# Hybrid attention and state-space layer on eight cores: a decay tile, a third u buffer and the tables of block 3 are placed elsewhere in SBUF, and two weight panels are loaded later

## The chip, the cores and the metric

The kernel runs on all eight cores of one Trainium2 chip. Each core computes the output of 64 of the 512 tokens; nothing is exchanged between the cores, so each of them also computes what it needs of all tokens. The metric is the device time of one launch, in microseconds (us), of the slowest core. Lower is better.

Five engines run at the same time on a core and meet only at semaphores: TensorE (PE in the profile, its weight loads PEld), VectorE (DVE), ScalarE (ACT), GpSimd (POOL) and SyncE (SP), whose queue here only issues DMAs. Every engine takes its own instructions strictly in the order of the program.

## What is computed

The layer is cut here to what matters for the change. `h` is the modulated norm of the latent tokens, `hc` that of the 256 context tokens; `u` is one part of the input projection, 512 wide, in 32 groups of 16 channels with 64 complex states each.

```python
def s5_states(u, p, init_f, init_b):                # u: tokens x 512
    for sfx, init, reverse in (("f", init_f, False), ("b", init_b, True)):
        lam_bar = jnp.exp(lam * dt)
        b_bar = ((lam_bar - 1.0) / lam)[..., None] * bmat
        bu = jnp.einsum("gnc,bsgc->bsgn", b_bar, ug)
        _, xs = lax.associative_scan(_ssm_combine, (a, bu), reverse=reverse, axis=1)
def s5_readout(u, xs_f, xs_b, p):                    # y = d_skip * u + C_f x_f + C_b x_b

a_l = latent_attention(q_l, k_l, v_l, k_c, v_c) @ p["w_o_attn"]   # weight panels "wo"
s_l = ssm_glu(s5_readout(u, xs_f, xs_b, p), p["w_glu"])           # "glu"
x = x + g1 * merge_branches(a_l, s_l, gl, p["w_out"])             # "gate", "wout"
x = x + g2 * conv_ffn(modulate(rmsnorm(x, p["norm2_g"]), sh2, sc2), p)   # "up", "down"
```

## The kernel before, in words

**Weights.** All weights pass through SBUF as 84 panels of 1 MB (a few are smaller) in the order of the list `STREAM`: mod1, ckv, kr, u, mod2, cq, ukv, uq, 8 gate, 2 wo, 4 glu, 4 wout, 22 up, 11 down. A panel takes 8 KB of each partition. Early panels go round through six slots, `ring[0]` to `ring[5]` at 0, 8, 16, 24, 32 and 40 KB; from the gates on only slots 0 to 2. From panel `N_LATE` on (in the kernel before: glu 0) they go round through a longer list, `LATE_TURN`, of slots that other tiles give back: `LATE` has the address of each and the semaphore count at which its earlier tenant is done, `LATE_RING` the same for the six early slots. In the kernel before the two wo panels are early panels, in slots 0 and 2, and slot 1 is left out for them.

**Who loads.** SP issues every panel with `load(n)`, which first waits until the former tenant of the slot is done. Between the loads SP carries two jobs of the state model: `ustage`, the tokens of u brought back from DRAM, and for each block b the Toeplitz tile `TTm[b % 2]`, which goes out to DRAM as `Kf` (after `kf_ready`) and comes back in eight strided DMAs. As SP takes its instructions in order, a load written behind such a job waits for it too. In the kernel before glu 0 is loaded behind the TTm job of block 2, and glu 1 and all that follow behind that of block 3.

**The state model.** The 32 groups are worked in four blocks b of eight groups. Tokens are taken in chunks of 8, so there are 96 chunks. For a block:
- ACT orders u (`group_order`), PE turns it (`turn_u(b, 0)`, `turn_u(b, 1)`), ACT copies it out of PSUM to `U_[b % 3]` and `Ub` (`chunks_of_u`);
- POOL (DVE for block 1) makes the tables `CP_[b]` (`cp_table`) and `BP_[b]` (`bp_table`); PE turns BP (`turn_bp`), ACT copies it back as `Win_[b]` (`windows`);
- ACT makes the diagonal blocks `bbd` (`diagonal_blocks`), PE the chunk kernels (`kernels_of_chunks`), DVE copies those to `Kf` (`chunk_kernels`);
- PE multiplies (`products_of_u`, counted by `v_mm`), DVE turns the result by the table E (4 tensor_tensor from PSUM), runs two scans with the tile `decay_[b % 2]`, multiplies back and writes `SBD` (4 instructions, `state_ready` goes up by 4);
- PE makes the outputs of the block (`outputs(b)`, counted by `y_mm`) and DVE turns them (`turn_outputs(b)`, L1385).

The order is written out by hand on each engine. On PE it is, for b = 0 to 3: turn_u(b+1, both), kernels_of_chunks(b+1), outputs(b-1), turn_bp(b+1), products_of_u(b+1); then wo, outputs(3), glu, wout, up, down. On DVE the loop over b is: four instructions from PSUM, `turn_outputs(b-1)`, `chunk_kernels(b+1)`, the two sums, two scans, products, SBD. On ACT it is, for b = 0 to 2: diagonal_blocks(b+1), chunks_of_u(b+1, 0), window_outputs(b-2), chunks_of_u(b+1, 1), group_order(b+2), windows(b+1), decays(b+1).

**Where the change bites.** Two of ACT's steps wait for a place in SBUF and not for data. `decay_[1]` lies at 177.25 KB, in the part of the table E that DVE reads until block 0 is finished, and `U_[2]` at 180.25 KB in the same table:

```python
                    act.wait_ge(state_ready, 4 * max(b - 1, 1))     # decays(b), b >= 1
                if d == 0 and b == 2:
                    act.wait_ge(state_ready, 4)                     # chunks_of_u(2, 0)
```

On POOL the tables of block 3 are begun after `pool.wait_ge(o_mm, H)`, since `CP_[3]` at 151.5 KB and `BP_[3]` at 138 KB lie where attention has its keys and values.

## Time and profile before

| | |
|---|---|
| time, median of 3 runs | 452.95 us (452.12 to 454.46) |
| time of the profiled execution | 453.24 us |
| its spans, cores 0 to 7 | 448.8, 448.0, 451.2, 447.0, 450.3, 449.8, 451.4, 449.4 us |
| mean granted clock, cores 0 to 7 | 0.958, 0.954, 0.947, 0.954, 0.947, 0.958, 0.947, 0.958 |
| busy on core 6 (span 451.4 us) | PE 366.6, DVE 291.9, POOL 221.6, ACT 163.7 us |
| moved by DMA | 97.34 MB |

The profile is of core 6, the slowest. All times in the rows below are microseconds from the start of that core's span unless a row says another core. The profiled execution took 1.84 us more than its span, and 0.29 us more than the median of the runs.

### The profile page before, as it was taken

The page shows a single profiled execution, that of the slowest core. Times are in us where ns is not written, and L with a number is a line of the kernel's source. Part 1 is how long each engine was busy: PE and PEld are TensorE (multiplying, and loading weights), DVE is VectorE, ACT ScalarE, POOL GpSimd, SP SyncE. Part 2 cuts the span into 40 slices and gives each one's busy share as a digit, 9 for nine tenths or more (in the row PEclk, how much of TensorE's full clock was granted, in tenths as well). Part 3 has the DMA queues.
Part 4 walks back from the last instruction along what each step waited for, and adds up shares of the span by engine and source line. Part 5 has one row for each costly group of instructions (what it writes and reads, how often), then busy time and mean ns, then how long its engine had stood idle before and what let it go on. Part 6 is the DMA issues. An engine that isn't in the chain of part 4 may idle for free.

```text
span 451.4 us, 6761 instructions; the slowest of 8 cores (447.0 to 451.4 us)
## 1 busy us (share of the span) xinstructions
PE 366.6 (81%) x2487; PEld 243.0 (54%) x2487; DVE 291.9 (65%) x644; ACT 163.7 (36%) x365; POOL 221.6 (49%) x258
## 2 busy tenths in 40 slices
PE   0148799999882499989986729869997999999995
PEld 0036577544350145656575628835365878888731
DVE  6740463998899999942675985996325466666511
ACT  2565401410120133123566435312233475566310
POOL 1193099999999997999989970101000000000000
PEclk9999889999997599989999958989999899999999
DMA  7999969999994006631900321589999999999400
GB/s 207 320 347 279 327 139 327 323 321 317 289 289 163 1 0 229 213 118 24 280 25 1 71 46 26 148 215 336 338 346 343 341 340 333 319 337 343 178 1 23
DMA packets 22979, 97.34 MB, mean 216 GB/s; under 512 B 3584, under 2 KB 9568, under 8 KB 12962
## 3 DMA queue, kind: packets, MB, share of 16 engines
q1 hardware_dynamic: 22002, 95.20, 66.2%
q10 hardware_dynamic: 944, 1.70, 1.0%
q8 instruction: 20, 0.33, 0.3%
q14 instruction: 13, 0.11, 0.1%
HBM read 94.57 MB, written 2.33 MB: 215 GB/s over the span
## 4 chain that ended last, share of the span: by engine, by line
PE 41%; DVE 10%; issue 4%; ACT 2%; DVEq 0%; ACTq 0%
PE ps L1551 26%; PE ps L1937 4%; PE ps L1727 2%; DVE W L1431 2%; PE ps L1918 2%; DVE W L1086 2%; PE ps L1777 2%; DVE SBD L1086 1%; PE ps L1716 1%; DVE tmpB L1086 1%; DVE tmpA L1086 1%; PE ps L1863 1%; PE ps L1736 1%; PE ps L1836 1%; PE ps L1822 1%
## 5 line engine op out<-in xcount | busy, mean ns | idle before, releaser
L1192 DVE SCALAR_TENSOR_TENSOR ring<-ring,c_row 128x1024 f32<-128x1024 f32 x32 | 49.6, 1569 | 14.4 <-DMA ring<-in_panels 13.8
L1094 DVE SCALAR_TENSOR_TENSOR cv<-ps,VEC,cv 128x64 f32<-128x64 f32 x88 | 23.0, 282 | 32.2 <-ACT cv L1057 30.6
L1551 PE MATMUL ps<-ring,h2T 128*67 128x256 f32 x176 | 41.9, 381 | 0.3 <-DVE ring_lo L482 0.3
L1551 PE MATMUL ps<-ring,xnT 128*128 128x512 f32 x96 | 41.5, 592 | 0.0
L1551 PE MATMUL ps<-ring,hoT 128*66 128x256 f32 (+1 forms) x160 | 35.5, 381 | 2.5 <-DMA ring<-in_panels 2.5
L1551 PE MATMUL ps<-ring,ckv 128*128 128x512 f32 x48 | 23.6, 650 | 16.0 <-DVE V L1090 15.2
L1551 PE MATMUL ps<-up_hi,h2T_hi 128*67 128x256 f32 x88 | 29.2, 332 | 2.9 <-DVE ring_lo L482 2.9
L1593 PE MATMUL ps<-ring,cs 128*32 128x256 f32 x128 | 10.3, 447 | 25.3 <-DMA ring<-in_panels 24.5
L1551 PEld LDWEIGHTS ps<-ring,hoT 128*66 128x66 f32 x160 | 22.7, 143 | 14.8 <-issue 4.0
L1551 PEld LDWEIGHTS ps<-ring,xnT 128*128 128x128 f32 x96 | 18.2, 190 | 22.1 <-issue 22.0
L1551 PEld LDWEIGHTS ps<-ring,h2T 128*67 128x67 f32 x176 | 23.0, 140 | 10.7 <-ACT Usb L1048 0.4
L638 POOL TENSOR_TENSOR pt<-E,zp 128x512 f32<-128x512 f32 (+5 forms) x28 | 28.2, 1006 | 0.0
L1645 PE MATMUL ps<-kvw,xnT 128*128 128x288 f32 x96 | 26.3, 440 | 1.6 <-DVE xnT L1091 1.6
L482 DVE TENSOR_TENSOR ring_lo<-ring,up_hi 128x1024 fp32r<-128x1024 f32 x22 | 26.6, 1218 | 0.0
L1551 PEld LDWEIGHTS ps<-ring,ckv 128*128 128x128 f32 x48 | 9.8, 210 | 28.6 <-DVE V L1090 17.0
L1551 PE MATMUL ps<-ring_lo,h2T_hi 128*67 128x256 f32 x88 | 25.1, 285 | 0.0
L1551 PE MATMUL ps<-up_hi,h2T_lo 128*67 128x256 f32 x88 | 25.1, 285 | 0.0
L763 POOL TENSOR_TENSOR gdiag<-ident,modb 128x1024 f32<-128x1024 f32 x2 | 3.8, 1902 | 42.0 <-PE ps L1863 25.0
L1645 PEld LDWEIGHTS ps<-kvw,xnT 128*128 128x128 f32 x96 | 19.9, 209 | 7.5 <-issue 1.6
L638 POOL TENSOR_TENSOR E<-E,zp 128x512 f32<-128x512 f32 (+5 forms) x28 | 22.5, 805 | 2.2
L1048 ACT ACTIVATE Usb<-ps,row_scale 67x256 f32<-67x256 f32 x22 | 10.3, 469 | 35.8 <-PE ps L1551 35.8
L476 ACT ACTIVATE up_hi<-ring 128x1024 fp32r<-128x1024 f32 x22 | 23.1, 1049 | 0.0
(272 smaller groups left out, 867.0 us busy)
## 6 DMA issues: line engine op xcount, KB each, us to landing
ring<-in_panels SPq DMA_DIRECT2D x78, 1024.0 KB, 17.3
xall<-in_x SPq DMA_DIRECT2D x1, 2048.0 KB, 14.7
TTm<-kf_scratch SPq DMA_DIRECT2D x32, 64.0 KB, 2.7
u_scratch<-ust ACTq DMA_DIRECT2D x6, 256.0 KB, 9.2
ring<-in_panels SPq DMA_DIRECT2D x2, 768.0 KB, 11.3
ustage<-u_scratch SPq DMA_DIRECT2D x8, 192.0 KB, 4.6
ring<-in_panels SPq DMA_DIRECT2D x2, 576.0 KB, 10.4
xall<-in_ctx SPq DMA_DIRECT2D x1, 1024.0 KB, 18.8
```

Source lines behind the costliest of these rows:

```text
L476: act.activation(up_hi[f % 4][:, :], ring[SLOT[n]][:, PW // 2:], ACT.Copy).then_inc(up_hi_ready, 1)
L482: dve.tensor_tensor(ring_lo[SLOT[n]][:, PW // 2:], ring[SLOT[n]][:, PW // 2:], up_hi[f % 4][:, :].bitcast(F32), ALU.subtract).then_inc(up_ ...
L638: ch(pool.tensor_tensor(o_, x_.to_broadcast(shape), y_.to_broadcast(shape), ALU.mult))
L1048: act.activation(Usb[f % 3][:, :], own_bank("up", f)[0:ROWS + 1, 0:256], ACT.Identity, scale=row_scale[:, 0:1]).then_inc(up_read, 1)
L1086: return V_.tensor_tensor(o_, x_, y_, op)
L1094: return V_.scalar_tensor_tensor(out=o_, in0=x_, scalar=s, in1=y_, op0=op0, op1=op1)
L1192: ins = V_.scalar_tensor_tensor(out=w[:, i, :] if last else vjunk[:, :], in0=w[:, i, :], scalar=1.0, in1=c_[:, :], op0=ALU.mult, op1=ALU.m ...
L1431: ch(V_.tensor_tensor_scan(w, decays, w, 0.0, ALU.mult, ALU.add))
L1551: ins = pe.matmul(out_, w_, x_, start=(first and i == 0), stop=(last and i == len(wx) - 1))
L1593: ins = pe.matmul(bank[6 + p % 2][g:g + 32, 0:256], cs[:, k, :], w[:, k, :], start=k < 4, stop=k >= 4)
L1645: ins = pe.matmul(bank[t][:, 0:KVL + ROPE], xnT[:, k, P * t:P * t + P], kvw[:, k, :], start=k == 0, stop=k == KD - 1)
L1937: ins = pe.matmul(bank[4][OWN * half:OWN * half + OWN, :], actT[:, k, :], w[:, kk, 512 * half:512 * half + 512], start=k == 0, stop=k == K ...
```

## The change

- `decay_[1]` moves from 177.25 to 12 KB (slot 1) and `U_[2]` from 180.25 to 142 KB. `decays(b)` now waits for `decay_ready` 3b and, only for b of 2 and more, for `state_ready` 4b-4; for block 1 no wait on the state is left. The wait of `chunks_of_u(2, 0)` is dropped.
- `TTm[0]` moves from 11.125 to 138 KB, `U_[1]`, `Pm1` and `PT1` by 0.9 to 1 KB.
- `CP_[3]` moves from 151.5 to 0 KB and `BP_[3]`/`Win_[3]` from 138 to 16 KB. POOL waits for the last early panels in slots 0, 1 and 2 and no longer for `o_mm` H.
- `N_LATE` is now wo 0. The wo panels leave slots 0 and 2: wo 0 goes to a new slot at 151.5 KB (free at `v_mm` 1, used once), wo 1 to 197.375 KB. SP issues wo 0, wo 1 and glu 0 behind the TTm jobs of blocks 1, 2 and 3, and glu 1 and all others after that. `ustage` is issued behind the last early load rather than ahead of wo 0.
- Some slots get another count or place in the turn: 181.25 KB is free at `state_ready` 8 (before `y_mm` 3), 138 KB at `y_mm` 3 (before `v_mm` 4), slot 2 at `v_mm` 4, slot 0 at `y_mm` 4. `LATE_TURN` has 16 slots before and after.

```diff
--- before.py
+++ after.py
@@ -59,16 +59,16 @@
 OWN_STAGES = ("cq", "uq", "gate", "glu", "wo", "wout", "up", "down")
 
 RING, RING_MID = 6, 3
-N_CQ, N_MID, N_LATE = STREAM.index("cq") + 2, STREAM.index("gate") + 2, STREAM.index("glu")
-
-LATE = ((197.375, "v_mm", 2), (113, "y_mm", 2), (122, "u_group", 3 * NB), (130, "u_group", 3 * NB), (97, "v_mm", 3),
-        (181.25, "y_mm", 3), (168, "bp_T", 16), (138, "v_mm", 4), (189.375, "y_mm", 4), (105, "yown_ready", 2))
-LATE_RING = {1: ("y_mm", 4), 3: ("state_ready", 16), 4: ("state_ready", 16), 5: ("state_ready", 16)}
+N_CQ, N_MID, N_LATE = STREAM.index("cq") + 2, STREAM.index("gate") + 2, STREAM.index("wo")
+
+LATE = ((151.5, "v_mm", 1), (197.375, "v_mm", 2), (113, "y_mm", 2), (122, "u_group", 3 * NB), (130, "u_group", 3 * NB),
+        (97, "v_mm", 3), (181.25, "state_ready", 8), (168, "bp_T", 16), (138, "y_mm", 3), (189.375, "y_mm", 4), (105, "yown_ready", 2))
+LATE_RING = {0: ("y_mm", 4), 1: ("y_mm", 4), 2: ("v_mm", 4), 3: ("state_ready", 16), 4: ("state_ready", 16), 5: ("state_ready", 16)}
 SMALL, WIDE = RING, RING + 1
 LATE_SLOTS = range(WIDE + 1, WIDE + 1 + len(LATE))
 N_SLOTS = WIDE + 1 + len(LATE)
 
-LATE_TURN = list(LATE_SLOTS)[:8] + [0, 2, 3, 4, 5, 1] + list(LATE_SLOTS)[8:]
+LATE_TURN = list(LATE_SLOTS)[1:9] + [2, 3, 4, 5, 0, 1] + list(LATE_SLOTS)[9:]
 
 GIVEN_BACK = (("mod1", 8), ("mod2", 16), ("u", 2), ("cq", 2), ("ukv", 1), ("uq", 2), ("gate", 8), ("wo", 2))
 
@@ -84,8 +84,6 @@
         n_of.setdefault(stage, []).append(n)
         slots = [SMALL] if stage == "kr" else [WIDE] if stage == "ckv" else list(range(RING if n < N_CQ else RING - 1 if n < N_MID else RING_MID))
 
-        if n >= STREAM.index("wo"):
-            slots.remove(1)
 
         def release(i):
             if i not in last:
@@ -93,7 +91,7 @@
             stage = STREAM[last[i]]
             return back.index((stage, n_of[stage].index(last[i])))
 
-        s = LATE_TURN[(n - N_LATE) % len(LATE_TURN)] if n >= N_LATE else min(slots, key=release)
+        s = LATE_SLOTS[0] if n == N_LATE else LATE_TURN[(n - N_LATE - 1) % len(LATE_TURN)] if n > N_LATE else min(slots, key=release)
         slot.append(s)
         before.append(last.get(s))
         count[s] = count.get(s, 0) + 1
@@ -315,11 +313,11 @@
         dtmp = at("dtmp", 108.5, [P, PB * 9 * GC])
         btmp = at("btmp", 155, [P, PB * 8 * GC])
         EE = [at(f"E{h}", kb, [P, 2, 2, 8, NK]) for h, kb in enumerate((177.25, 24))]
-        BP_kb = (189.375, 197.375, 97, 138)
+        BP_kb = (189.375, 197.375, 97, 16)
         BP_ = [at(f"BP{b}", kb, [P, 2, 2, PB, P]) for b, kb in enumerate(BP_kb)]
 
         Win_ = [at(f"Win{b}", kb, [P, 2, 2, PB, P]) for b, kb in enumerate(BP_kb)]
-        CP_kb = (67.25, 112, 36, 151.5)
+        CP_kb = (67.25, 112, 36, 0)
         CP_ = [at(f"CP{b}", kb, [P, 2, 2, PB, 9 * GC]) for b, kb in enumerate(CP_kb)]
         TMP = at("TMP", 197.375, [P, 44, 32])
         Bld = at("Bld", 202.875, [P, 2, NP, GC])
@@ -336,8 +334,8 @@
         krg = at("krg", 111, [P, NT, ROPE])
         stk2 = at("stk2", 111.75, [P, NT, H])
         kT = [at(f"kT{h}", kb, [QK, NTOK]) for h, kb in enumerate((145, 148, 151, 154, 90.75, 93.75, 87.25, 105))]
-        Pm = [at("Pm0", 108, [ROWS, NTOK]), at("Pm1", 8, [ROWS, NTOK])]
-        PT = [at("PT0", 157, [P, NT, ROWS]), at("PT1", 11, [P, NT, ROWS])]
+        Pm = [at("Pm0", 108, [ROWS, NTOK]), at("Pm1", 9, [ROWS, NTOK])]
+        PT = [at("PT0", 157, [P, NT, ROWS]), at("PT1", 12, [P, NT, ROWS])]
         otok = at("otok", 165, [ROWS, H * VD])
 
 
@@ -346,10 +344,10 @@
         utok_b = [at(f"utok_b{i}", kb, [NK, GB // 2 * L * GC]) for i, kb in enumerate((45.5, 65.25))]
         W = at("W", 87.25, [P, 2, 2, PB, NK])
         Ub = at("Ub", 93.375, [P, GB, NK])
-        U_ = [at(f"U{i}", kb, [P, GB, NK]) for i, kb in enumerate((147.125, 8, 180.25))]
-        TTm = [at(f"TTm{i}", kb, [P, GB, P]) for i, kb in enumerate((11.125, 189.375))]
+        U_ = [at(f"U{i}", kb, [P, GB, NK]) for i, kb in enumerate((147.125, 9, 142))]
+        TTm = [at(f"TTm{i}", kb, [P, GB, P]) for i, kb in enumerate((138, 189.375))]
         SBD = [at(f"SBD{i}", 150.1875 + 0.625 * i, [P, 2, PB, 2, WIN]) for i in range(2)]
-        decay_ = [at(f"decay{i}", kb, [P, 2, PB, NK]) for i, kb in enumerate((76.25, 177.25))]
+        decay_ = [at(f"decay{i}", kb, [P, 2, PB, NK]) for i, kb in enumerate((76.25, 12))]
         tmpA = at("tmpA", 160.5, [P, 2, PB, NK])
         tmpB = at("tmpB", 163.5, [P, 2, PB, NK])
         Kf = at("Kf", 109, [P, 15 * GC])
@@ -521,14 +519,12 @@
                     sp.dma_start(row_mask[:, :], a["row_mask"]).then_inc(consts_in, 16)
                     sp.dma_start(rope_own[:, :], a["rope_own"]).then_inc(consts_in, 16)
                     sp.dma_start(rope[:, :, :], a["rope"].rearrange("(t p) n -> p t n", p=P)).then_inc(consts_in, 16)
-                if n == N_OF["wo"][0]:
-
-                    sp.wait_ge(k_T, 2 * H)
-                    for i in range(3):
-                        sp.wait_ge(u_out[i], 16 * (NT // 3))
-                    for j in range(L):
-                        sp.dma_start(ustage[:, L - 1 - j, :], u_dram.rearrange("(k j) c -> j k c", j=L)[j]).then_inc(utok_in, 16)
                 load(n)
+            sp.wait_ge(k_T, 2 * H)
+            for i in range(3):
+                sp.wait_ge(u_out[i], 16 * (NT // 3))
+            for j in range(L):
+                sp.dma_start(ustage[:, L - 1 - j, :], u_dram.rearrange("(k j) c -> j k c", j=L)[j]).then_inc(utok_in, 16)
 
             for b in range(NB):
                 sp.wait_ge(kf_ready, b + 1)
@@ -541,9 +537,9 @@
                 for j in range(L):
                     sp.dma_start(TTm[b % 2][GC * j:GC * j + GC, :, :],
                                  kf_dram[b].rearrange("(g c) m -> c g m", c=GC)[:, :, GC * j:GC * j + P]).then_inc(tt_in[b % 2], 16)
-                if b == 2:
-                    load(N_LATE)
-            for n in range(N_LATE + 1, len(STREAM)):
+                if b >= 1:
+                    load(N_LATE + b - 1)
+            for n in range(N_LATE + 3, len(STREAM)):
                 load(n)
             sp.wait_ge(ost_ready, 1)
             sp.dma_start(out[:, 0:D // 2], ost[0:OWN, :]).then_inc(out_done, 16)
@@ -752,8 +748,10 @@
             pool.wait_ge(q_T, 2)
             cp_table(2)
 
-            pool.wait_ge(o_mm, H)
+            used(pool, last_of(0, N_LATE))
+            used(pool, last_of(1, N_LATE))
             cp_table(3)
+            used(pool, last_of(2, N_LATE))
             bp_table(3)
 
             def gate_diag(r):
@@ -900,8 +898,6 @@
             def chunks_of_u(b, d):
 
                 u_ = Ub if d else U_[b % 3]
-                if d == 0 and b == 2:
-                    act.wait_ge(state_ready, 4)
                 if d == 0 and b >= 3:
                     act.wait_ge(y_mm, b - 2)
                 for i in range(2):
@@ -949,7 +945,9 @@
                 if b == 0:
                     act.wait_ge(e_ready, 2)
                 else:
-                    act.wait_ge(state_ready, 4 * max(b - 1, 1))
+                    act.wait_ge(decay_ready, 3 * b)
+                    if b >= 2:
+                        act.wait_ge(state_ready, 4 * b - 4)
                 decay = decay_[b % 2]
                 keep = r8[:, :].rearrange("p (d m) -> p d m", d=2)[:, :, PB * b:PB * b + PB]
                 act.activation(decay[:, :, :, 0], keep, ACT.Copy, scale=0.0).then_inc(decay_ready, 1)
```

## Rows read from the trace of the kernel before

**Rows 1.** Waits, 228 to 312 us: who waited for whom: us, times, longest.

```profile
PE ps L1822 <- ACT U L909: 13.0, 3, 11.3
...
DVE yturn L1385 <- PE ps L1781: 7.6, 2, 7.3
```

**Rows 2.** Timeline of ACT: start, us, line, tiles, count, idle before and releaser.

```profile
252.01 2.06 ACT L965 ACTIVATE Win<-ps 128x512 f32<-128x512 f32 x4
265.42 0.22 ACT L955 ACTIVATE decay<-r 128x8 f32<-128x8 f32 x1 [11.34 <-DVE SBD L1086]
...
267.22 0.87 ACT L909 ACTIVATE U<-ps 128x384 f32<-128x384 f32 x2
```

**Rows 3.** Timeline of PE, blocks 1 to 3 of the state model.

```profile
248.93 2.46 PE L1551 MATMUL ps<-CP,bbd 128*32 128x128 f32 x32
...
256.01 0.88 PE L1822 MATMUL ps<-order,utok 96*128 96x96 f32 x8
...
269.68 3.86 PE L1551 MATMUL ps<-CP,bbd 128*32 128x128 f32 x29
...
276.18 1.96 PE L1796 MATMUL ps<-ident,BP 128*128 128x128 f32 x16
...
287.58 0.38 PE L1781 MATMUL ps<-TTm,U 128*10 128x128 f32 x2
...
296.94 1.20 PE L1777 MATMUL ps<-CP,SBD 128*10 128x128 f32 x32 [4.29 <-DVE SBD L1086]
...
300.02 0.67 PE L1781 MATMUL ps<-TTm,U 128*10 128x128 f32 x8
...
308.48 1.06 PE L1777 MATMUL ps<-CP,SBD 128*10 128x128 f32 x32 [0.15 <-DVE SBD L1086]
...
310.45 0.40 PE L1781 MATMUL ps<-TTm,U 128*10 128x128 f32 x8
```

**Rows 4.** Timeline of DVE, end of block 0 to block 3.

```profile
260.63 4.76 DVE L1086 TENSOR_TENSOR SBD<-tmpA,tmpB 64x80 f32<-64x80 f32 x4
...
268.02 0.95 DVE L1086 TENSOR_TENSOR W<-ps,E 128x768 f32<-128x768 f32 x1
276.29 0.45 DVE L1385 STREAM_TRANSPOSE yturn<-ps 128x256 f32<-128x256 f32 x1 [7.32 <-PE ps L1781]
...
283.80 1.04 DVE L1086 TENSOR_TENSOR SBD<-tmpA,tmpB 64x80 f32<-64x80 f32 x4
...
288.34 0.44 DVE L1385 STREAM_TRANSPOSE yturn<-ps 128x256 f32<-128x256 f32 x1
...
300.74 0.45 DVE L1385 STREAM_TRANSPOSE yturn<-ps 128x256 f32<-128x256 f32 x1 [0.27 <-PE ps L1781]
```

**Rows 5.** The same on core 0: the idle time ahead of the same instruction.

```profile
274.70 0.45 DVE L1385 STREAM_TRANSPOSE yturn<-ps 128x256 f32<-128x256 f32 x1 [6.58 <-PE ps L1781]
```

**Rows 6.** Stretches of core 6: busy us of each engine, granted clock, DMA share, GB/s.

```profile
272.00:274.00 2.00, 2.00 (x34) 1.67 (x33) 0.00 (x0) 0.67 (x2) 0.00 (x0) 0.54 0.00 0
...
300.00:302.00 2.00, 1.45 (x18) 0.52 (x7) 1.73 (x4) 0.76 (x2) 0.00 (x0) 0.71 0.94 279
...
312.60:342.80 30.20, 28.97 (x114) 14.25 (x113) 8.25 (x24) 9.24 (x20) 1.90 (x1) 1.00 1.00 342
342.80:427.00 84.20, 81.00 (x545) 66.89 (x544) 52.27 (x140) 46.84 (x107) 0.00 (x0) 0.98 0.95 323
```

**Rows 7.** Timeline of POOL: start of CP 3 and end of BP 3.

```profile
234.51 1.22 POOL L638 TENSOR_TENSOR CP<-CT,LP 128x576 f32<-128x576 f32 x1 [1.73 <-PE ps L1551]
...
267.61 1.27 POOL L665 TENSOR_TENSOR BP<-BP,pt 128x512 f32<-128x512 f32 x1
```

**Rows 8.** Timeline of SP: TTm of block 3, then the late panels.

```profile
291.82 3.63 SPq L542 DMA_DIRECT2D TTm<-kf_scratch  x8
295.50 113.80 SPq L503 DMA_DIRECT2D ring<-in_panels  x40
```

**Rows 9.** Timeline of ACT: the first use of an up panel.

```profile
333.45 1.04 ACT L476 ACTIVATE up_hi<-ring 128x1024 fp32r<-128x1024 f32 x1
```

## The prediction

> **What bounds the kernel now.** I read the views in this order: the spans of the cores, the chain of waits of core 6, the waits between 228 and 312 us, and then the timelines of the engines in that stretch, since that is where the change works.
>
> The reader is to see first that the late part of the kernel leaves nothing but TensorE: from 312.6 to 342.8 us PE is busy 28.97 of 30.2 us, from 342.8 to 427 us 81.00 of 84.2 us [rows 6]. Whatever moves the start of the glu products moves the end by as much, as long as the panels arrive in time.
>
> In the state model before it the bound is DVE. From the turn of one block's outputs to that of the next it takes 288.34 - 276.29 = 12.05 us and has no gap in between [rows 4]. There is one hole: ahead of the first turn DVE sat idle for 7.32 us, from 268.97 (268.02 + 0.95) to 276.29, waiting for PE's outputs(0) [rows 1, 4]. PE was late because it stood idle for 11.35 us itself, from 256.89 (256.01 + 0.88) on, until ACT copied u of block 2, at 267.22 to 268.09 [rows 1 to 3]. ACT was late because it had finished Win of block 1 at 254.07 (252.01 + 2.06) and then waited 11.34 us to write the decay tile of block 1, until DVE had written the last SBD of block 0, at 265.4 [rows 2, 4]. After that came, one after the other, decay, bbd, U (ACT), turn_u and the chunk kernels (PE, 3.86 us at the lower clock) and only then outputs(0). The wait is one for a place only: nothing that ACT writes there depends on block 0.
>
> **The change part by part.**
>
> *Step 1: ACT's wait goes.* With decay 1 and U 2 out of the table E, ACT goes on at 254.07. From the start of the decays to the end of the U copy it took 268.09 - 265.42 = 2.67 us [rows 2], so it would be done at 256.7; but it needs turn_u(2, 0), which ends at 256.89, so U is copied until about 257.8. The wait put in its place, for the decays of block 0, is for ACT's own writes of 10 us before and costs nothing. PE then turns the second half (0.88 us) and makes the chunk kernels (2.46 us [rows 3]), done near 261.3 to 262. Then it waits for the states of block 0, at 265.4: outputs(0) is released by DVE itself, with some 4 us to spare.
>
> *Step 2: outputs(0).* Its length is bounded by two rows. Outputs(3) took 308.48 to 310.85, 2.37 us, with PE busy before it. Outputs(2) took 296.94 to 300.69, 3.75 us, after a gap of 4.29 us and with the granted clock at its lower level [rows 3, 6]. The new gap is of the second kind (261.3 to 265.4). So outputs(0) ends between 265.4 + 2.4 = 267.8 and 265.4 + 3.75 = 269.15. DVE isn't free before 268.97. So the turn goes from 276.29 to between 269.0 and 269.25; I take 269.15, a gain of 7.15 us. The Trainium skill ("TensorE: Matmul & The Clock Gate", section "HAM oscillation — how this bites in real kernels") says that a pause of PE that is long enough sends the array back to half rate, so that the work after each such pause starts slowly. It speaks for the slow end here, and by it the gain would be 7.1, without it 7.3 us.
>
> *Step 3: what follows is rigid.* From the turn on, DVE needs 12.05 us for the block. PE's part beside it, from turn_bp(2) at 276.18 to the end of outputs(1) at 287.96 (287.58 + 0.38), is 11.78 us, so DVE had 0.38 us of slack [rows 3, 4]. After the earlier gaps the granted clock was at its lower level (0.50, 1.2 GHz) and came back to the upper (1.00, 2.4 GHz) in the stretch of 272 to 274 us, whose mean is 0.54, 4 to 6 us after PE had started again at 268.24, and in that of 300 to 302 us (0.71) after the start at 296.94 [rows 3, 6]. Counted from 265.4 that is 269.4 to 271.2, so up to 2 us of turn_bp(2) may run at the lower level. Slow work costs 57% more at most (3.86 against 2.46 us), some 0.7 us on what 2 us hold; less the slack 0 to 0.4 us remain. I take 0.15. Blocks 2 and 3, wo, outputs(3) and everything after keep their distances.
>
> *Step 4: POOL's tables of block 3 start earlier.* POOL ended CP 2 at 232.78 (234.51 - 1.73) and waited 1.73 us for attention [rows 7]. The panels that it waits for now, the gates, were used before attention began. So its work ends 1.7 us earlier, at about 267.2 instead of 268.88. Its tables are not needed before turn_bp(3), so as such this gives nothing. But POOL and DVE disturb each other: the four SBD instructions took 4.76 us in block 0, while POOL worked, and 1.04 us in block 1, after it had stopped [rows 4, 7], 0.93 us more each, about what one POOL instruction takes. POOL at 267.2 still outlasts block 0 of DVE (265.4), so I count no gain. The phase between the two shifts, however, and one collision more or less is 1.1 us to either side. Block 1's instructions with two operands in SBUF come after 270 and meet nobody. The Trainium skill ("SBUF — State Buffer", section "SBUF: two separate sides") has GpSimd and a VectorE instruction with two SBUF inputs share one pair of ports as a lock held for a whole instruction; the rows agree in kind.
>
> *Step 5: the wo panels and SP's queue.* wo 0 is issued behind the TTm job of block 1 (about 262), wo 1 behind that of block 2 (about 277 after the shift), glu 0 behind that of block 3. wo is used first at about 294 (301.2 less 7.1); a panel at 342 GB/s is 3.07 us [rows 6], so there is room. DMAs that now stand between the TTm jobs: one 1 MB load at a time, gone before the next Kf; before, glu 0 stood in just this place in block 2. Cost nothing; if that cover is gone, one panel's 3.1 us on a TTm that has 8 us or more. The two panels that no longer load during attention give nothing, since nothing waits there for DMA.
>
> *Step 6: the late stream.* Before, 40 panels started at 295.50 behind TTm [rows 8]. Now 41 start (glu 0 too), at 295.50 - 7.1 = 288.4. Panel up 0 was the eighth of them (3 glu, 4 wout): 295.5 + 8 x 3.07 = 320.1, first used at 333.45 [rows 9], 13.4 us to spare. Now it is the ninth: 288.4 + 9 x 3.07 = 316.0 against 326.3, 10.3 us to spare. Margin shrinks by one panel, and it isn't used up. Later, an up panel costs PE 81.00 / 22 = 3.7 us or less against 3.07 us for its load, so it doesn't shrink further.
>
> **Sum.** 453.24 - 7.15 (steps 1, 2) + 0.15 (step 3) + 0 (steps 4 to 6) = 446.24 us for the profiled execution. The median of the runs lay 0.29 us under that execution, so 446.0 us is the forecast. On the other cores the hole is 6.6 to 7.3 us (core 0: 6.58 [rows 5]); core 6 was the slowest and has the full hole, core 2 stood at 451.2, so the slowest core should gain 6.8 to 7.1.
>
> **The rivals.**
>
> *A: the lower clock lasts through block 1's products on PE.* For it: outputs(0) starts on a pause. Against it: the level came back within 6 us each time. From outputs(0) to the end of products_of_u(2) PE has about 4.7 us of work; 57% more is 2.7, less the slack of 0.38 is 2.3 us. Time 446.0 + 2.3 = 448.3.
>
> *B: POOL's new phase saves DVE one or two collisions in block 0.* For it: POOL is 1.7 us nearer its end. Against: it still covers block 0. One collision is 1.1 us: 444.9.
>
> *C: the gain is given back in the late stage, because panels are late.* It needs the margin of 10.3 us to be gone before up 0, that is 4.2 us a panel instead of 3.07. Rows 6 show 342 and 323 GB/s, and it would need about 250. If every us after that is lost too, nothing of the 7 is left at 5.0 us a panel. The time would be 450 to 453.
>
> *D, the other side: slower.* The change trades one pause of PE of 11.35 us for shorter ones in each block. If the array then stayed at its lower level from 265 us to the end of block 2, PE's 11.78 us a block would become 18.5 and it would take the bound from DVE: 18.5 - 12.05 = 6.4 us more in each of blocks 1 and 2, and 3.75 - 2.37 = 1.4 us in outputs(3), together 14 us. It decides from 13 us of such work on (7.0 and the slack of 0.38 are used up at 0.57 a us); from 17 us on the kernel is slower by over 2.3 us. Time 446.0 + 14 = 460. Against: every row with PE busy is back at 1.00 within 6 us.
>
> *E: the hole isn't closed,* since something else holds outputs(0): TTm 0, the tables, `kf_ready`. Each was there before 262 us by the timelines. Time 453.
>
> **How the numbers follow.** The forecast (445.5 to 446.9 by its own terms and the spread of a median) has 0.68, A 0.13, B 0.09, C 0.04, D 0.03, E 0.03. The range takes in A and B with their bounds: 444.6 to 448.4. About 0.5%, 2.3 us, is what a measurement of this kernel can tell from no change; below 450.7 is faster. Faster: the forecast, A, B and a part of C, 0.92; same: E and the rest of C, 0.05; slower: D, 0.03.
>
> **What the profile of the changed kernel would show.** Step 1: ahead of ACT L955 of block 1 no idle time, at about 254. Step 2: ahead of DVE L1385 of block 0 an idle of under 0.4 us, at about 269; PE's gap of 11.35 us becomes two of about 1 and 4 us. Step 3: from that turn to the next 12.0 to 12.5 us; wrong, if L1385 of block 1 now has an idle time over 0.5 us (A). Step 4: POOL L638 CP at 232.8 with no wait; DVE's block 0 as long as before within 1.1 us. Step 5: SP loads single panels at about 262 and 277, and PE's wo has no wait for a DMA. Step 6: 41 panels from about 288, PE without waits for `ring` from glu on. The prediction is wrong if the span of core 6 is above 446.8 or under 443.

## The result

The changed kernel takes 447.0 us in the median of 4 runs (446.36 to 460.43), the kernel before took 453.7 us in the median of its 4 (452.12 to 466.26); the ratio is 0.986 with a 95% interval of 0.982 to 0.990, a gain of 1.4%. The forecast was 446.0 us with a range of 444.6 to 448.4. The profiled execution took 446.88 us and its slowest core 445.0 us, against 453.24 and 451.4 us. In some executions cores of one or both halves of the chip run some per cent slower, whatever the kernel, at a lower granted clock (0.90 to 0.92 on four cores of the run of 460.43 us): the ratios leave such runs out (without them the two medians are 446.9 and 453.0 us), and as most cores did so on the chip of the first four experiments, I compare the stages of each core in the traces there.

The profile after is of core 0. First the waits between 226 and 306 us (who waited for whom: us in total, times, longest). ACT's 11.3 us for the decay tile, PE's 11.3 us for U and POOL's wait ahead of CP 3 are gone, and DVE's turns wait for PE only once, for 0.5 us [rows 1].

```profile
ACT Win L963 <- PE ps L1794: 13.5, 4, 6.5
...
PE ps L1775 <- DVE SBD L1084: 6.4, 2, 4.0
...
PE ps L1820 <- ACT U L905: 2.4, 3, 0.8
...
DVE yturn L1383 <- PE ps L1779: 0.5, 1, 0.5
```

The timeline of ACT (start, length, line, tiles, count, idle before it): the decays of block 1 follow Win at once, at 255.12, where they had stood at 265.42 [rows 2].

```profile
253.20 2.06 ACT L963 ACTIVATE Win<-ps 128x512 f32<-128x512 f32 x4 [1.58 <-PE ps L1794]
255.12 0.24 ACT L953 ACTIVATE decay<-r 128x8 f32<-128x8 f32 x1
...
257.78 0.87 ACT L905 ACTIVATE U<-ps 128x384 f32<-128x384 f32 x2 [0.90 <-PE ps L1820]
```

The timeline of PE: the chunk kernels of block 2 are done at 262.04 (259.58 + 2.46), outputs(0) waits 2.5 us for DVE's states and takes 264.53 to 268.06, 3.5 us, against the 2.4 us of outputs(3) [rows 3]. Its first 32 matmuls with SBD take 1.06 us, the second 32 take 1.96.

```profile
259.58 2.46 PE L1549 MATMUL ps<-CP,bbd 128*32 128x128 f32 x32
264.53 1.06 PE L1775 MATMUL ps<-CP,SBD 128*10 128x128 f32 x32 [2.50 <-DVE SBD L1084]
...
265.67 1.96 PE L1775 MATMUL ps<-CP,SBD 128*10 128x128 f32 x32
267.38 0.68 PE L1779 MATMUL ps<-TTm,U 128*10 128x128 f32 x8
267.98 2.44 PE L1794 MATMUL ps<-ident,BP 128*128 128x128 f32 x16
```

The clock was still at its upper level when outputs(0) began, and fell a microsecond later. Stretches of core 0 (us, busy us of PE, PEld, DVE, ACT, POOL, granted clock, DMA share, GB/s):

```profile
264.00:265.00 1.00, 0.47 (x20) 0.47 (x24) 0.97 (x2) 0.00 (x0) 1.00 (x2) 1.00 0.68 115
265.00:266.00 1.00, 1.00 (x40) 0.94 (x32) 1.00 (x2) 0.00 (x0) 0.92 (x2) 0.79 0.81 205
266.00:267.00 1.00, 1.00 (x28) 0.84 (x24) 1.00 (x2) 0.00 (x0) 0.81 (x1) 0.50 0.95 393
269.00:270.00 1.00, 1.00 (x11) 1.00 (x10) 0.96 (x3) 0.87 (x2) 0.00 (x0) 1.00 0.00 0
```

The timeline of DVE: its first turn follows the four reads of block 1 without a gap, where it had stood idle 7.32 us (6.58 us on this core) [rows 4, 5]. The next comes 12.16 us later. The four SBD instructions of block 0 are as slow as before.

```profile
259.83 4.65 DVE L1084 TENSOR_TENSOR SBD<-tmpA,tmpB 64x80 f32<-64x80 f32 x4
...
267.12 0.95 DVE L1084 TENSOR_TENSOR W<-ps,E 128x768 f32<-128x768 f32 x1
268.10 0.45 DVE L1383 STREAM_TRANSPOSE yturn<-ps 128x256 f32<-128x256 f32 x1
...
280.26 0.45 DVE L1383 STREAM_TRANSPOSE yturn<-ps 128x256 f32<-128x256 f32 x1
...
292.85 0.45 DVE L1383 STREAM_TRANSPOSE yturn<-ps 128x256 f32<-128x256 f32 x1 [0.45 <-PE ps L1779]
```

The timeline of POOL, without a wait ahead of CP 3 [rows 7]:

```profile
231.04 1.40 POOL L681 TENSOR_TENSOR CP<-CP,pt 128x576 f32<-128x576 f32 x1
232.52 1.22 POOL L634 TENSOR_TENSOR CP<-CT,LP 128x576 f32<-128x576 f32 x1
...
265.53 1.28 POOL L661 TENSOR_TENSOR BP<-BP,pt 128x512 f32<-128x512 f32 x1
```

The timeline of SP's queue, with the wo panels and glu 0 behind their TTm jobs [rows 8]:

```profile
261.41 0.43 SPq L501 DMA_DIRECT2D ring<-in_panels  x1
...
275.87 0.43 SPq L501 DMA_DIRECT2D ring<-in_panels  x1
...
287.62 115.28 SPq L501 DMA_DIRECT2D ring<-in_panels  x41
```

**Where the time went, over all cores.** Cut each core's span at two instructions of DVE: the first of block 0 and the last turn of outputs. Block 0 is counted from its first instruction to the end of its last SBD instruction. The means over the eight cores, worked out from the timelines of all cores, in us:

| stage | before | after | difference |
|---|---|---|---|
| up to DVE's block 0 | 240.61 | 240.55 | -0.06 |
| DVE's block 0 | 23.81 | 23.41 | -0.40 |
| idle ahead of the first turn | 6.94 | 0.38 | -6.56 |
| idle ahead of the second and third turn | 0.46 | 0.54 | +0.08 |
| rest of the state model | 37.95 | 37.95 | 0 |
| last turn to the end | 139.73 | 139.89 | +0.16 |
| span | 449.49 | 442.73 | -6.76 |

So the mean core gained 6.8 us, nearly all of it at the hole. The slowest core gained 6.4: two cores end at 445.0. Core 7 came to block 0 at 242.00, 1.45 us after the mean, and its block 0 took 24.53 us, 1.1 more than the mean. Core 0 was 0.7 us late at block 0, and its last stage took 142.0 us and not the 139.1 to 139.3 of five others. The later experiments are about the lengths of block 0 and of the last stage; why a core comes late to block 0 was not tried.

### The profile page after: what moved, and what is told of

It is laid out like the page before. It is cut to its first block, busy times and chain, and to the rows that moved or that the text cites. A ratio compares the mean times of both kernels' runs of the same rounds, so it can differ in the third digit from the quotient of the medians.

```text
span 445.0 us, 6765 instructions; the slowest of 8 cores (441.0 to 445.0 us)
## 1 busy us (share of the span) xinstructions
PE 365.3 (82%) x2487; PEld 241.4 (54%) x2487; DVE 295.5 (66%) x644; ACT 163.5 (37%) x365; POOL 221.1 (50%) x258
## 4 chain that ended last, share of the span: by engine, by line
PE 40%; DVE 10%; issue 4%; ACT 2%; DVEq 0%; ACTq 0%
PE ps L1549 25%; PE ps L1935 4%; DVE W L1429 2%; PE ps L1725 2%; PE ps L1775 2%; PE ps L1916 2%; DVE W L1084 2%; PE ps L1714 2%; DVE SBD L1084 1%; DVE tmpB L1084 1%; DVE tmpA L1084 1%; PE ps L1861 1%; PE ps L1734 1%; PE ps L1834 1%; DVE ring_lo L480 1%
## 5 line engine op out<-in xcount | busy, mean ns | idle before, releaser
L1190 DVE SCALAR_TENSOR_TENSOR ring<-ring,c_row 128x1024 f32<-128x1024 f32 x32 | 51.3, 1624 | 10.1 <-DMA ring<-in_panels 9.5
L1549 PEld LDWEIGHTS ps<-ring,hoT 128*66 128x66 f32 x160 | 22.7, 143 | 12.1 <-issue 2.3
L1549 PEld LDWEIGHTS ps<-ring,ckv 128*128 128x128 f32 x48 | 9.8, 210 | 27.6 <-DVE V L1088 15.7
L1549 PE MATMUL ps<-ring_lo,h2T_hi 128*67 128x256 f32 x88 | 24.6, 279 | 0.0
L634 POOL TENSOR_TENSOR pt<-E,zp 128x512 f32<-128x512 f32 (+5 forms) x28 | 24.6, 877 | 0.0
L1549 PE MATMUL ps<-up_hi,h2T_lo 128*67 128x256 f32 x88 | 24.6, 279 | 0.0
## 6 DMA issues: line engine op xcount, KB each, us to landing
xall<-in_x SPq DMA_DIRECT2D x1, 2048.0 KB, 15.7
```

Source lines behind the costliest of these rows:

```text
L634: ch(pool.tensor_tensor(o_, x_.to_broadcast(shape), y_.to_broadcast(shape), ALU.mult))
L1190: ins = V_.scalar_tensor_tensor(out=w[:, i, :] if last else vjunk[:, :], in0=w[:, i, :], scalar=1.0, in1=c_[:, :], op0=ALU.mult, op1=ALU.m ...
L1549: ins = pe.matmul(out_, w_, x_, start=(first and i == 0), stop=(last and i == len(wx) - 1))
```

## The experiments

### Is it ACT's wait?

The changed kernel was timed again on the chip of the next three kernels.

> The changed kernel itself, beside the variants on the same chip. All theories: 446 to 447.5 us, some 6.5 us under the kernel before; ahead of the first turn of outputs (DVE yturn) no idle time over 1 us; DVE's block 0 takes 22.6 to 24.6 us from core to core, against 23.8 on every core of the kernel before.

Ratio to the kernel before 0.9855, 95% interval 0.966 to 1.005: the same ratio as the first measurement, but on this chip too wide to rest anything on. In its trace two cores took 163.7 and 163.8 us in the last stage. The other six had 0 to 0.90 us of idle time ahead of the first turn, and their block 0 took 21.4 to 24.6 us, under the 22.6 expected at its low end.

```diff
# decay_waits, in decays(b)
-                    if b >= 2:
-                        act.wait_ge(state_ready, 4 * b - 4)
+                    act.wait_ge(state_ready, 4 * max(b - 1, 1))
```

> Only the wait of the decays of block 1 for the states of block 0 is put back. Theory W (the gain is ACT's wait and nothing else): ACT idles 10 to 11 us again ahead of L955/953, DVE 6.5 to 7.4 us ahead of the first turn, and the time is that of the kernel before less at most 0.5 us: 452.3 to 453.3. Rival P (part of the gain is POOL's earlier start or the panels' new places): the time stays 1 us or more under the kernel before, 451.5 or less.

Measured: ratio 0.995 (0.986 to 1.004), so at most 1.4% of gain is left, and the times alone don't settle between W and P. The trace does: the idle time ahead of the first turn is back on every core, 6.37 to 7.33 us. ACT idled 6.2 to 10.5 us ahead of the decays (10 to 11 expected). Beside it DVE's block 0 took 19.4 to 23.4 us on this chip, not 23.8, so ACT's wait ended sooner. Both theories hold a part. The hole is ACT's wait; something else shortens block 0.

```diff
# u2_waits, in chunks_of_u(b, d)
+                if d == 0 and b == 2:
+                    act.wait_ge(state_ready, 4)
```

> Only the wait of U 2 for the states of block 0 is put back; the decays of block 1 don't wait. Theory W in its strong form (the chain behind the wait is serial: decay, bbd, U, turn, kernels, outputs): only decay and bbd, 1.8 us on ACT, are taken out of the chain, so the time is 1.8 us under the kernel before, about 451, and DVE idles 5 to 5.6 us ahead of the first turn. Rival: moving decay 1 alone is most of the gain, as the release count of U 2 alone would be covered: under 449.

Ratio 0.992 (0.986 to 0.999), an interval that holds both the 0.996 of W and the 0.991 of the rival. In the trace the idle time ahead of the first turn was 4.55 to 5.94 us on the eight cores, against 6.37 to 7.33 with the wait ahead of the decays: 1.6 us less in the mean (5.24 against 6.83), where 1.8 was expected. The chain behind the wait is serial, and both tiles had to be moved: decay 1 alone brings the hole from 6.94 us in the kernel before to 5.24, a quarter of the gain, and U 2 alone, which is the kernel decay_waits, to 6.83, next to nothing.

### What is POOL's earlier start worth?

```diff
# pool_waits
             used(pool, last_of(1, N_LATE))
+            pool.wait_ge(o_mm, H)
             cp_table(3)
```

> Only POOL's wait for the end of attention ahead of CP 3 is put back. Theory N (the earlier start is worth nothing): the time is that of the changed kernel within 0.5 us. Rival P: DVE's block 0 goes back to 23.8 us on every core (it was 23.2 on most cores of the changed kernel, 22.7 to 24.5 in all), and the time is 0.6 us more, 447.5.

Ratio 0.995 (0.988 to 1.002), about 3 us above what either theory has; the times on this chip don't decide here either. In the trace block 0 took 23.83 to 23.88 us on the six cores that reached it before 245 us, and 24.15 and 24.17 on two that came at 249 to 250. That is close to the uniform length of the kernel before, as P says. From the start of block 0 to the last turn the cores took 63.36 us in the mean, against 62.28 in the changed kernel: 1.1 us. The two late cores also idled 0.9 and 2.0 us ahead of the second turn; without them the mean is 63.0, and the difference 0.7 us. Against the six cores of after_again above (61.8 us, the same chip) it is 1.2 us. The timeline of POOL on core 0 shows the wait put back, 4.69 us on this chip (start, length, line, tiles, count, idle before it):

```profile
229.10 1.40 POOL L681 TENSOR_TENSOR CP<-CP,pt 128x576 f32<-128x576 f32 x1
235.19 1.22 POOL L634 TENSOR_TENSOR CP<-CT,LP 128x576 f32<-128x576 f32 x1 [4.69 <-PE ps L1550]
```

With the wait, POOL's tables are tied to the attention that DVE also follows, and the two meet in the same phase: POOL's last BP instruction ended 27.3 us after the start of block 0 on all eight cores of the kernel before and on the six cores above. Without it that distance varies, and block 0 with it, but not in one direction. In the changed kernel core 5 still had 27.3 us and took 23.8 us; six cores with 25.0 to 25.8 took 22.7 to 23.4; core 7 with 24.4, the last to reach block 0, took the longest, 24.5. Only a core that comes much later gains much: on this chip those that came at 245 to 247 us took 21.4 to 21.9 us (traces of after_again, decay_waits and u2_waits), and core 5 of decay_waits, which came at 252.21 with a distance of 18.1, took 19.36 us. From the start of block 0 to the last turn that core gained 2.7 us on cores 6 and 7 of the same trace, less than in block 0, as it idled 1.4 us ahead of the second turn. Theory N, that the earlier start is worth nothing, doesn't hold: its worth is about 1 us in the mean, about half of it in block 0; that rests on one trace of each kernel.

```diff
# no_tables3: CP and BP of block 3 are cleared, not worked out
-            cp_table(3)
-            bp_table(3)
+            for done, table in ((cp_ready, CP_[3]), (bp_ready, BP_[3])):
+                for d in range(2):
+                    pool.memset(table[:, :, d], 0.0).then_inc(done, 1)
+                    pool.wait_ge(done, 5 + d)
```

> The changed kernel, but POOL only clears the tables CP and BP of block 3 instead of working them out, so the outputs of block 3's channels are not those of the reference. It shows what DVE's block 0 costs with POOL silent. Theory L (DVE and POOL shut each other out, instruction by instruction): block 0 of DVE takes 12.9 us (12.0 of block 2 and 0.9 for its second set of chunk kernels) instead of 22.7 to 24.5; its four SBD instructions take 1.04 us, not 4.65. Rival M (block 0 is long for another reason, such as its first use of the tiles or DMA traffic): it stays over 20 us. The gain at the end is less than 10 us, since PE's chunk kernels of blocks 1 and 2 become late: 5 to 8 us.

Block 0 took 13.14 or 13.15 us on six cores and 14.33 or 14.34 on two; one execution took 441.62 us, 5.3 us under the changed kernel's 446.88. The timeline of DVE on core 0 has the scans and the SBD instructions at their undisturbed lengths:

```profile
248.16 3.41 DVE L1431 TENSOR_TENSOR_SCAN W<-decay,W 128x768 f32<-128x768 f32 x2
253.47 1.04 DVE L1086 TENSOR_TENSOR SBD<-tmpA,tmpB 64x80 f32<-64x80 f32 x4
```

So 10 of the 23.4 us of block 0 are DVE waiting for POOL's instructions, theory L. Of these, 3.30 us come back as idle time ahead of the first turn on all cores, since PE's outputs(0) is then late, and 1.5 to 1.8 us as idle time ahead of block 1. From the start of block 0 to the last turn the cores took 56.7 us in the mean instead of 62.3, so 5.6 us are left.

### Block 0 with fewer instructions that meet POOL

```diff
# psum_block0, only for b == 0
-                tt(tmpB[:, :, :, :], vr, es, ALU.mult).then_inc(v_read, 1)
-                ch(tt(tmpA[:, :, :, :], vi, es, ALU.mult))
-                tt(W[:, 1], vi, ec, ALU.mult).then_inc(v_read, 1)
+                    ch(tt(W[:, 1], vi, ec, ALU.mult))
+                    ch.wait()
+                    ch(tt(vr, vr, es, ALU.mult))               # over the PSUM operand
+                    ch(tt(vi, vi, es, ALU.mult))
...
+                    tt(W[:, 1], vr, W[:, 1], ALU.add).then_inc(v_read, 1)
+                    tt(W[:, 0], W[:, 0], vi, ALU.subtract).then_inc(v_read, 1)
...
+                tB = bank[7][:, 0:4 * PB * WIN]...             # in place of tmpB, up to SBD
```

> The changed kernel, with two of DVE's temporaries of block 0 in PSUM: the products with the imaginary table are written over the PSUM operand, and tmpB of the window products lies in bank 7. Then 2 sums and 4 SBD instructions have one operand in SBUF instead of two. Theory L: these no longer wait for POOL (1.0 us of the second sum, 3.6 us of the four SBD), so DVE's block 0 takes about 18.5 us instead of 23.2; of these 4.7 us some 1 to 2 are lost again, to PE's outputs(0), which is not ready sooner than about 264, and to one or two collisions in block 1, which now begins before POOL ends: 2.5 to 4 us are left at the turn of block 1. Rival M: block 0 stays within 1 us.

Block 0 took 17.8 to 19.4 us, 18.6 in the mean, and the SBD instructions 1.03 us instead of 4.65. From its start to the last turn: 59.46 us against 62.28, a gain of 2.8 us, inside the expectation. One execution took 444.55 us; in it six cores took 140.6 to 142.0 us in the last stage, where the changed kernel had three such cores. On cores 0 and 6 block 1 took 16.2 us from turn to turn instead of 12.05, and on cores 1, 2 and 4 12.9 to 14.4. The same is seen on core 3 of the last kernel below, where POOL is still at BP 3 when DVE begins with block 1 (timeline of DVE, kernel psum_and_fill): the sum takes 1.85 us instead of 0.95, the scans 4.36 instead of 3.41.

```profile
256.52 1.03 DVE L1084 TENSOR_TENSOR SBD<-tmpA,ps 64x80 f32<-64x80 f32 x4
...
262.40 0.95 DVE L1084 TENSOR_TENSOR W<-W,tmpA 128x768 f32<-128x768 f32 x1
263.27 1.85 DVE L1084 TENSOR_TENSOR W<-W,tmpB 128x768 f32<-128x768 f32 x1
265.17 4.36 DVE L1440 TENSOR_TENSOR_SCAN W<-decay,W 128x768 f32<-128x768 f32 x2
```

And POOL's timeline on the same core, with the two instructions that stand beside the sums and the first scan. Just before, with DVE reading PSUM, the same two forms took 1.11 and 1.28 us.

```profile
262.41 1.91 POOL L634 TENSOR_TENSOR pt<-BB,LP 128x512 f32<-128x512 f32 x1
264.39 1.86 POOL L661 TENSOR_TENSOR BP<-BP,pt 128x512 f32<-128x512 f32 x1
```

The ends show that the two engines take turns: the first sum ends at 263.35, POOL's pt 0.97 us later at 264.32, the second sum 0.80 us later at 265.12, POOL's BP 1.13 us later at 266.25, and the two scans, 3.41 us by themselves, 3.28 us later at 269.53.

### The clock behind PE's pauses

In the changed kernel PE pauses 2.9 us ahead of the first products with up_hi. On core 0 the granted clock fell near the end of that pause, on core 1 it did not. Stretches of core 0 (us, busy us of PE, PEld, DVE, ACT, POOL, granted clock, DMA share, GB/s):

```profile
339.00:341.00 2.00, 0.00 (x0) 0.00 (x0) 1.80 (x7) 0.00 (x0) 0.00 (x0) 0.92 0.98 320
341.00:343.00 2.00, 1.58 (x8) 1.61 (x9) 2.00 (x3) 0.00 (x0) 0.00 (x0) 0.50 1.04 360
345.00:347.00 2.00, 2.00 (x7) 1.05 (x6) 0.00 (x0) 0.67 (x1) 0.00 (x0) 0.50 0.95 356
```

Two of these stretches on core 1, without the fall:

```profile
341.00:343.00 2.00, 1.61 (x13) 1.61 (x14) 2.00 (x3) 0.00 (x0) 0.00 (x0) 1.00 0.98 360
345.00:347.00 2.00, 2.00 (x17) 1.79 (x16) 0.00 (x0) 0.82 (x3) 0.00 (x0) 1.00 1.05 369
```

Core 0 took 142.0 us from the last turn to the end, core 1 139.2. Four kernels fill PE's pauses with matmuls whose result is never read (an identity against a tile of ones, into PSUM bank 0).

```diff
# fill_up: 20; fill_up11: 11
             for p in range(4):
                 pe.wait_ge(h2_ready, p + 2)
+                if p == 2:
+                    filler(0, 20)
# fill_state: 22 and 32; fill_state8: 8 and 14
             def outputs(b):
+                if b in (0, 2):
+                    pe.wait_ge(u_evac, 12 if b == 0 else 16)
+                    filler(0, 22 if b == 0 else 32)
```

> The changed kernel, with 20 matmuls of no use (about 2.4 us) in PE's pause of 2.9 us ahead of the first products with up_hi. From DVE's last turn to the end of the span the changed kernel took 139.2 us on five cores, 140.5 on two and 142.0 on one, whose granted clock fell behind that pause. Theory C (the pause makes the clock fall): 139.2 us, within 0.3, on all eight cores. Rival (the clock falls there for another reason): one or more cores at 140.4 or above.

The clock stayed at 1.00, but the last stage took 140.5 to 140.7 us on all cores: I had mis-sized the filler. Each of these fp32 matmuls is two instructions in the trace, and 20 took 4.63 us, where the pause had 2.9. So this run doesn't decide between theory C and its rival. The time of the one execution, 448.01 us, is that of core 3, whose block 0 took 24.8 us.

> The changed kernel, with 22 and 32 matmuls of no use in PE's pauses ahead of outputs(0) and outputs(2). Theory C: the granted clock stays at 1.00 from block 1 on, outputs(0) and outputs(2) take 2.4 us as outputs(3) does, and no DVE turn has an idle time over 0.2 us ahead of it (up to 1.0 us ahead of the first and 0.3 to 1.0 us ahead of the third in the changed kernel), so each core reaches its last turn 0.5 to 1.5 us sooner after the start of block 0. Rival: the fillers themselves delay outputs(0), as PE has less than 2.6 us to spare on some cores, and the idle time ahead of the first turn grows.

Mis-sized too: 5.2 and 7.4 us of filler stood in pauses of 2.5 and 4 us, and the idle time ahead of the first turn grew to 0 to 3.8 us and ahead of the third to 1.6 to 1.9, as the rival says for PE without room. Behind the fillers outputs(0) and outputs(2) took 2.37 us on all eight cores, which is the first half of theory C.

> The changed kernel with 11 idle matmuls instead of 20 ahead of the first products with up_hi. With 20 they took 4.63 us, 1.7 us more than the pause of 2.9 us, and every core took 140.5 to 140.7 us from the last turn to the end, with the granted clock at 1.00. 11 take 2.55 us and fit. Theory C (the pause costs through the clock): 139.2 us within 0.3 on all eight cores, and the slowest core no more than its own delay from earlier stages. Rival: 2.55 us of work isn't enough, and one or more cores still have 140.4 us or more.

All eight cores: 139.1 or 139.2 us. Theory C holds here, and in the two kernels of the next section, which have the same filler, on all eight cores again. 11 took 2.62 us (timeline of PE, core 0), and the clock stood at 1.00 behind them:

```profile
336.11 2.62 PE L1767 MATMUL ps<-ones,ident 128*128 128x128 f32 x22
```

The time of one execution was 446.95 us, no better than that of the changed kernel: cores 1 and 2 came to block 0 at 242.1 and 242.2 and had 23.8 and 24.6 us in it.

> The changed kernel with 8 idle matmuls ahead of outputs(0) and 14 ahead of outputs(2), instead of 22 and 32, which took 5.2 and 7.4 us, longer than the pauses. Now 1.9 and 3.3 us. Theory C: outputs(2) takes 2.4 us and the idle time ahead of the third turn (0.3 to 1.0 us before) goes on all cores, that ahead of the first (0 to 1.0 us) on most; from the start of block 0 to the last turn less its own block 0 each core takes 0.3 to 1.0 us less than in the changed kernel (38.5 to 39.4 us there). Rival: the order of PE's work is fixed by y_turned and DVE, and the idle times only move: no change.

No idle time ahead of the first and the third turn on any core, and from the start of block 0 to the last turn less block 0 itself 37.75 to 38.0 us instead of 38.4 to 39.5. Outputs(2) took 2.37 us on all cores and outputs(0) on seven; on core 4, where PE still paused 2.66 us, it took 3.53. The timeline of PE on core 1 shows the two outputs at 2.4 us behind their filler:

```profile
259.64 2.05 PE L1767 MATMUL ps<-ones,ident 128*128 128x128 f32 x16
263.74 1.06 PE L1783 MATMUL ps<-CP,SBD 128*10 128x128 f32 x32 [2.04 <-DVE SBD L1084]
...
265.70 0.40 PE L1787 MATMUL ps<-TTm,U 128*10 128x128 f32 x8
...
283.18 3.39 PE L1767 MATMUL ps<-ones,ident 128*128 128x128 f32 x28
287.82 1.06 PE L1783 MATMUL ps<-CP,SBD 128*10 128x128 f32 x32 [1.25 <-DVE SBD L1084]
```

The last stage, however, took 140.6 to 140.9 us on all eight cores: the granted clock of 341 to 344 us was 0.50 to 0.87 on each, so it fell behind the up pause everywhere. One execution took 444.89 us.

### Together

The kernel both_fills has the 8, 14 and 11 idle matmuls; psum_and_fill has the two temporaries in PSUM, 14 idle matmuls ahead of outputs(2) and the 11.

> The changed kernel with idle matmuls only: 8 ahead of outputs(0), 14 ahead of outputs(2), 11 ahead of the first products with up_hi. Theory C: 139.2 us from the last turn to the end and no idle time ahead of a turn, on all cores: mean span 440 to 441, slowest core 441.5 to 443, ratio to the kernel before 0.977 to 0.982, against 0.986 for the changed kernel. Rival (the spread of the cores comes from before the state model and swallows it): 0.983 to 0.987.

Ratio to the kernel before 0.9792 (0.974 to 0.985). All eight cores: no idle time ahead of a turn, 139.1 to 139.4 us in the last stage, spans of 438.9 to 440.7. The slowest core ended at 440.7 us in this profiled execution, and at 443.5 and 443.6 in the two others that the ratio rests on, where 441.5 to 443 was expected. The interval overlaps that of the changed kernel (0.982 to 0.990), so the ratios alone don't show a gain; the stages do. Against the changed kernel the mean core took 61.0 us instead of 62.3 from block 0 to the last turn and 139.3 instead of 139.9 in the last stage, 1.9 us together. The spans are 3.0 us shorter in the mean; the rest, 1.2 us, is that the cores came to block 0 sooner (239.4 against 240.6), which no filler does, and it is why the spans came out 1 us lower than expected.

> The changed kernel with DVE's two temporaries of block 0 in PSUM, 14 idle matmuls ahead of outputs(2) and 11 ahead of the first products with up_hi. Theories L and C together: mean span of the cores 440.2 us in the kernel with PSUM alone, less 0.4 to 1.0 us of idle time at the third turn and 1.3 to 2.8 us of the late stage on the cores that had it: 438 to 439 us in the mean, slowest core 439 to 440.5, ratio to the kernel before 0.970 to 0.977. If the two gains don't add up (a core that is earlier meets POOL's gdiag or the end of POOL's tables in block 1): 0.978 to 0.983.

Ratio 0.9702 (0.965 to 0.976), 439.9 to 440.7 us in the three runs that the ratio rests on; in the trace spans of 435.6 to 438.9, mean 437.2, where 438 to 439 was expected: here too the cores came to block 0 1.0 us sooner than in the changed kernel. Its interval lies below that of the changed kernel (0.982 to 0.990). Block 0 takes 18.1 to 19.3 us and the last stage 139.2 us (139.4 on one core). Three cores still lose time in block 1 to POOL: 15.7 and 16.4 us from turn to turn on cores 0 and 3 and 14.7 on core 6, instead of 12.05.

## Why the prediction was right, and where it was not

The forecast was 446.0 us, measured were 447.0 in the median. Direction and mechanism held: the hole closes, and decay_waits brings it back. That the number came so near is in part luck, since the sum left out terms of opposite signs: the slowest core 0 came to block 0 0.4 us sooner than core 6 had done before and was 0.6 us shorter in it, and then lost 1.5 us more in the last stage.

*Step 1, ACT's wait goes: right.* The decays stand at 255.12 on core 0 and 254.52 on core 6 instead of 265.42. U was copied from 257.78 to 258.65 on core 0 and from 257.18 to 258.05 on core 6 (forecast: done at about 257.8), and the chunk kernels were done at 262.04 and 261.43 (261.3 to 262).

*Step 2, outputs(0) at the lower clock: right in kind, too narrow in size.* It took 3.5 us on core 0 and 3.4 on core 6, but 2.4 to 4.5 over the eight cores, where the bound was 2.4 to 3.75. The upper bound was the outputs(2) of core 6 alone; five other cores of the kernel before took 4.0 us there. So work at the lower clock costs up to 88% more (4.46 against 2.37 us), not 57% at most. The idle time left was forecast under 0.4 us. It was 0 to 1.0, 0.38 in the mean, and most on cores 2 and 7, where outputs(0) took 4.5 and 4.4 us. PE's pause was 2.4 us on core 6 and not 4.1, since DVE ended block 0 at 263.7 and not at 265.4. The clock rule of the Trainium skill ("TensorE: Matmul & The Clock Gate", section "HAM oscillation — how this bites in real kernels") spoke for the slow end, 7.1 against 7.3 us. On seven cores, with pauses of 2.4 to 5.3 us, the lower clock came as it says; on cores 0 and 6 only about a microsecond after the start of the work. On core 4, with a pause of 1.9 us, it did not come.

*Step 3, what follows is rigid: right up to the last turn, wrong behind it.* From the first turn to the second it took 12.03 to 12.28 us (forecast 12.0 to 12.5). But the statement that everything after outputs(3) keeps its distances failed: the last stage varied between 139.1 and 142.0 us from core to core, and had done so before, between 139.2 and 140.6, where the prediction took it as one length. Core 0 lost 2.8 us there, four tenths of the 6.6 us that it had gained up to its last turn. fill_up11 shows the cause, PE's pause of 2.9 us and the clock behind it.

*Step 4, POOL's earlier start counts nothing, one collision to either side: right for seven cores, just outside on one.* Block 0 went from 23.8 us on each core to 22.7 to 24.5, 0.4 us less in the mean; on core 4 it was 1.2 us shorter, the others stayed inside the 1.1 us. What I missed is how it depends on when the core arrives: on a core that came more than 10 us late block 0 was 4.4 us shorter (19.36 against 23.8). The reason that I gave, that POOL would still outlast block 0, holds: its last BP instruction ended at 266.81, DVE's block 0 at 264.48.

*Step 5, the wo panels: right.* SP issued them at 261.41 and 275.87 (forecast 262 and 277), and PE's wo began at 293.35 (forecast 294) without a wait for a DMA.

*Step 6, the late stream: right.* 41 panels from 287.62 (forecast 288.4), and from 305 us on PE on core 0 never waits for the DMA of a panel.

*The sum.* It took core 6 as the slowest before and after, with the hole as its only gain. Core 6 gained 8.8 us and ended at 442.6, under the 443 that the prediction had named as a sign of being wrong. The hole gave 7.3 us (7.15 forecast); the other 1.5 are a start of block 0 that was 0.96 us sooner and a block 0 that was 0.7 us shorter, less 0.2 from turn to turn. The sum has no term for the first, and no run shows what moved it; the second lies inside the doubt of step 4. The slowest cores of the new execution were 0 and 7, by the late stage of the one and the late arrival and the long block 0 of the other. The metric is a maximum over eight cores: the mean core gained 6.76 us, the maximum 6.4, against 7.0 in the sum. Of the rivals, A (the lower clock lasts into block 1's products) was seen in part, 2.4 and 2.6 us for the turn of BP on cores 0 and 6 instead of 1.96, but from turn to turn it stayed within 12.3; B (fewer collisions) was seen on core 4, by one collision, and at two thirds of one or less on the others; C, D and E not at all.

## What to carry to other kernels

A wait that guards only a place in SBUF is worth a search for all tiles behind the same serial chain: moving the decay tile alone would have brought a quarter, U alone next to nothing, both brought all. Where VectorE and GpSimd work side by side on SBUF, look at the lengths of the same VectorE instruction with GpSimd busy and idle; a temporary in PSUM takes the instruction out of the conflict. When the metric is the slowest core, cut every core's span at the same instructions before forecasting, since the spread between cores shows which stage decides after the change.

## What the runs showed of the hardware

- An fp32 instruction of VectorE with two operands in SBUF and one of GpSimd don't run at once: 4.65 us for four SBD instructions against 1.04 with GpSimd silent and 1.03 with one operand in PSUM. The Trainium skill ("SBUF — State Buffer", section "SBUF: two separate sides") states a lock on a shared pair of ports for a VectorE instruction with two SBUF inputs; the 1.03 us with one operand in PSUM, while GpSimd worked, agrees with it.
- A pause of TensorE of 2.4 to 5.3 us ahead of outputs(0) was followed by the lower clock (0.50, 1.2 GHz) on seven of eight cores of the changed kernel, one of 1.9 us on the eighth was not. Behind the up pause of 2.9 us it came on three of eight, at a cost of 1.2 and 1.5 us on two and 2.8 us on one. 2.6 us of matmuls without use in that pause kept the clock at 1.00 (2.4 GHz) and made the stage 139.1 to 139.2 us on all eight.
- Keeping the clock up at earlier pauses does not keep it up at a later one: with the pauses ahead of outputs(0) and outputs(2) filled, the last stage took 140.6 to 140.9 us on all eight cores of one execution, where five of eight had taken 139.2. Why it became uniform was not tried.
